# Token tiles of a four-layer hybrid backbone: another layout in memory, another queue, and their squares and norms one to two tiles ahead

## The edit

The token tiles are stored in memory as the partitions read them: each tile is an array of 128 x 8 x width. Only tile 0 is still loaded by SyncE. GpSimd issues the other four behind the eight modulation blocks (4 MB) and the first weight block. The wait of tile 1's load for the sixth modulation block is gone. The squares and the norm of tile 1 stand ahead of tile 0's modulation, those of tiles 2 and 3 behind the projection of tile 0, and those of tile 4 (context) behind the projection of tile 1.

```diff
@@ work_order
-    for n in range(2):
-        add(("cab", 0, n))
+    add(("cab", 0, 0))
+    for ti in (1, 2, 3):
+        add(("xload", 0, ti))
+    add(("cab", 0, 1))
+    add(("xload", 0, 4))
     ada_load()
     ada_load()
     add(("upad", 0))
     tl = tiles(0)
-    for c in range(NCH):
-        order.extend(stat(0, 0, c))
+
+    def stats(*which):
+        return [it for ti in which for c in range(NCH) for it in stat(0, ti, c)]
+
+    order.extend(stats(0))
     for b in range(8):
         add(("ada", 0, b))
         add(("adasum", 0, b))
     add(("amod", 0))
     before = {k: mods(0, ti) for k, ti in enumerate(tl)}
-    behind = {k: [it for c in range(NCH) for it in stat(0, ti, c)] for k, ti in enumerate(tl[1:])}
+    before[0] = stats(1) + before[0]
+    behind = {0: stats(2, 3), 1: stats(4)}
@@ build_program
-    xsT_d = din("xsT", [D, SPAN[0]])
-    xpT_d = din("xpT", [D, TP])
+    xt_d = {ti: din("x%d" % ti, [128, NCH, width(0, ti)]) for ti in range(4)}
+    xt_d[4] = din("xp", [128, NCH, TP])
@@ gpsimd_program
+                elif what == "xload":
+                    ti = it[2]
+                    pool.dma_start(out=XT[ti][:, :, 0:width(0, ti)], in_=xt_d[ti]).then_inc(*mark("x_in%d" % ti, by=16))
@@ sync_program
-            for ti in tiles(0):
-                nt = width(0, ti)
-                if ti == 1:
-                    w.wait_ge(*need("ada0_in5"))
-                src = xpT_d if ti == 4 else xsT_d[:, T0[ti]:T0[ti] + nt]
-                sp.dma_start(out=XT[ti][:, :, 0:nt], in_=src.rearrange("(c p) t -> p c t", p=128)).then_inc(*mark("x_in%d" % ti, by=16))
+            sp.dma_start(out=XT[0][:], in_=xt_d[0]).then_inc(*mark("x_in0", by=16))
@@ host
+def _tile(x):
+    return np.ascontiguousarray(x.T.reshape(NCH, 128, x.shape[0]).transpose(1, 0, 2))
```

More of the change, by code:

```diff
@@ L1479, in make_in_maps @@
         xs = xs[::-1] if c % 2 else xs
-        m["xsT"] = np.ascontiguousarray(xs[:SPAN[0]].T)
+        for ti in range(4):
+            m["x%d" % ti] = _tile(xs[T0[ti]:T0[ti] + width(0, ti)])
         xp = a["x_prompt"][2 * c:2 * c + 2].reshape(TP, D)
         xp = xp[::-1] if c % 2 else xp
-        m["xpT"] = np.ascontiguousarray(xp.T)
+        m["xp"] = _tile(xp)
         m["cvec"] = np.ascontiguousarray(np.stack([_fm(a["c"][b]), _fm(a["c_ctx"])], axis=2))
```

## What the kernel has to compute

```python
def rms_norm(x, g):
    x32 = x.astype(jnp.float32)
    y = x32 * lax.rsqrt(jnp.mean(x32 * x32, axis=-1, keepdims=True) + EPS)
    return y.astype(x.dtype) * g

def ada_params(cvec, w, b):
    m = jax.nn.silu(cvec) @ w + b
    return jnp.split(m, 3, axis=-1)          # shift, scale, gate

def modulate(x, g, shift, scale):
    return rms_norm(x, g) * (1 + scale[:, None]) + shift[:, None]

def conv_branch(h, w_in, dw_w, dw_b, ln_g, ln_b, w_out):
    a, b, z = jnp.split(h @ w_in, 3, axis=-1)
    u = a * jax.nn.sigmoid(b)
    u = lax.conv_general_dilated(u, dw_w[:, None, :], window_strides=(1,), ...) + dw_b
    u = layer_norm(u, ln_g, ln_b)
    u = jax.nn.silu(u) * jax.nn.silu(z)
    return u @ w_out

# each layer: x = x + gate * mixer(modulate(x, norm_g, shift, scale))
```

## Where the time went without the edit

| what | before |
| --- | --- |
| median of 3 runs | 2155.33 us |
| profiled execution, its time | 2154.84 us |
| its span, core 4 | 2153.8 us |
| SyncE issues the token loads (4 sample tiles, then the context tile) | 2.91 to 61.20 us, 61.25 to 65.19 us |
| tile 0 modulated on VectorE, from | 85.29 us |
| first projection matmul | 92.01 us |
| tanh of the context tile's first projection | 202.21 us |
| PE busy, 0 to 92 us | 6.64 us |
| PE busy, 92 to 215 us | 46.35 us, granted clock 0.64 |
| PE busy, 215 to 430 us | 177.33 us, granted clock 0.93, DMA share 0.78 |
| PE busy, 430 us to the end | 1561.76 us, granted clock 0.93 |

### Profiler output for the unedited kernel

The page is one execution under the profiler, slowest core; times in us unless marked ns, Lnnn a source line. Parts: engine busy times, 40 slices in busy tenths (PEclk is TensorE's granted clock), DMA queues, the critical chain, the costliest instruction groups (busy, mean ns, idle before and its releaser), DMA issues.

```text
span 2153.8 us, 56789 instructions; the slowest of 8 cores (2135.5 to 2153.8 us)
## 1 busy us (share of the span) xinstructions
PE 1792.1 (83%) x20272; PEld 1043.2 (48%) x20424; DVE 1007.1 (47%) x1995; ACT 1028.1 (48%) x2366; POOL 456.6 (21%) x712
## 2 busy tenths in 40 slices
PE   1124999378889999999999989975989999999996
PEld 1012555245546655566564535532545555555543
DVE  0112111077546756667683531106744666666735
ACT  1123333146565665556673433323655666666632
POOL 2000111143122223222230011014212222222300
PEclk9956999789989999999999999987989999999898
DMA  9414877751143123330231158663022222221213
GB/s 181 125 16 64 173 159 161 115 101 29 25 86 63 27 52 68 62 63 21 45 68 40 21 104 174 140 110 64 21 37 56 47 47 47 47 46 32 56 37 127
DMA packets 113518, 159.18 MB, mean 74 GB/s; under 512 B 24156, under 2 KB 87644, under 8 KB 111196
## 3 DMA queue, kind: packets, MB, share of 16 engines
q0 software_dynamic: 27168, 75.02, 21.2%
q1 hardware_dynamic: 86076, 80.51, 15.1%
HBM read 201.74 MB, written 22.99 MB: 104 GB/s over the span
## 4 chain that ended last, share of the span: by engine, by line
PE 72%; DMA 10%; ACT 6%; issue 5%; DVE 3%; SPq 2%; POOL 2%; ACTq 0%; DVEq 0%; POOLq 0%
PE PS L682 22%; PE PS L757 8%; PE PS L836 7%; PE PS L855 5%; PE PS L792 5%; PE PS L729 5%; PE PS L772 4%; PE PS L816 4%; DMA TR<-rs 3%; PE PS L827 3%; PE PS L864 3%; PE PS L825 2%; DMA ms<-MST 2%; DMA U<-us 2%; SPq L1299 2%
## 5 line engine op out<-in xcount | busy, mean ns | idle before, releaser
L1133 DVE TENSOR_REDUCE ST<-PS 128x1 f32<-128x896 f32 (+2 forms) x424 | 368.5, 869 | 327.2 <-PE PS L827 251.0
L1284 POOL TENSOR_TENSOR ST<-ST,POWS 128x1 f32<-128x1 f32 x424 | 230.7, 544 | 706.5 <-ACT P L1003 702.6
L1003 ACT ACTIVATE P<-PS,ST 128x896 bf16<-128x896 f32 (+2 forms) x424 | 351.7, 829 | 13.0 <-DVE ST L1133 11.0
L682 PE MATMUL PS<-HS,CAB 128*128 128x512 bf16 (+2 forms) x867 | 166.6, 347 | 91.8 <-ACT HS L898 87.7
L992 ACT ACTIVATE OS<-PS,ST 128x64 bf16<-128x64 f32 x424 | 133.5, 315 | 197.2 <-PE PS L855 167.1
L1142 DVE COPY PT<-PS 128x896 bf16<-128x896 bf16 (+2 forms) x424 | 214.6, 506 | 26.1 <-PE PS L855 23.0
L836 PE MATMUL PS<-IDB,P 128*128 128x128 bf16 x2264 | 204.0, 224 | 1.5 <-ACT P L1003 1.2
L836 PEld LDWEIGHTS PS<-IDB,P 128*128 128x128 bf16 x2264 | 128.5, 98 | 123.1 <-issue 111.6
L682 PEld LDWEIGHTS PS<-HS,CAB 128*128 128x128 bf16 x896 | 85.9, 100 | 166.6 <-issue 107.2
L898 ACT ACTIVATE HS<-T,MODS 128x256 bf16<-128x256 f32 (+5 forms) x176 | 80.7, 505 | 146.2 <-DVE T L1052 145.5
L1052 DVE SCALAR_TENSOR_TENSOR T<-X,AMOD,TR 128x512 f32<-128x512 f32 (+3 forms) x144 | 96.3, 701 | 115.1 <-DMA TR<-rs 115.1
(11 more groups left out here) (119 smaller groups left out, 2944.1 us busy)
## 6 DMA issues: line engine op xcount, KB each, us to landing
ADAW<-ada_w POOLq DMA_DIRECT2D x40, 512.0 KB, 6.7
U<-us SPq DMA_DIRECT2D x128, 135.0 KB, 4.7
NWP<-nwp POOLq DMA_DIRECT2D x16, 768.0 KB, 10.5
U<-up SPq DMA_DIRECT2D x64, 138.8 KB, 4.4
CAB<-cab POOLq DMA_DIRECT2D x16, 512.0 KB, 8.1
TM<-tm POOLq DMA_DIRECT2D x16, 480.0 KB, 7.4
U<-us SPq DMA_DIRECT2D x64, 75.0 KB, 4.8
ADA<-ada_w POOLq DMA_DIRECT2D x8, 512.0 KB, 21.1
```

Of the source, the lines that this page charges most:

```text
L682: ins = pe.matmul(bank(b, nt), lhsT=wt[:, c, col:col + 128], rhs=hid(ti, c, nt), start=(c == 0), stop=(c == NCH - 1))
L1003: act.activation(out=PB[k % 3][:, 0:nk], in_=PS[k % 2][:, lo:lo + nk], func=AF.Exp, bias=ST[k % 8][:, 1:2], scale=1.0, accum_out=ST[k % 8] ...
L1133: dve.tensor_reduce(out=ST[k % 8][:, 1:2], in_=PS[k % 2][:, lo:lo + key_count(unit)], axis=AX.X, op=ALU.max, negate=True).then_inc(*mark(" ...
L1284: pool.tensor_tensor(out=ST[k % 8][:, 3:4], in0=ST[k % 8][:, 2:3], in1=POWS[:, 0:1], op=ALU.pow).then_inc(*mark("inv", l, n, u))
```

## Measured

Change in run time: -2.8%.

The kernel became faster: the ratio of the times is 0.9715, with a 95% interval of 0.9638 to 0.9793. The executions after took 2091.30, 2099.38 and 2118.61 us, those before 2153.74, 2155.33, 2159.80 and 2159.92 us.

A forecast was written before the change was run, and what follows sets the result against it. TensorE, busy 53 of the first 215 us, was taken as held back by serial norm chains; savings of 28 and 48 us sum to 76, less 3 given back: 2082 us, 8 times in 10 between 2062 and 2103.

The forecast's parts named there:

- two terms: Before the context tile's tanh: tile 0's earlier modulation saves 28 us, the later tiles' rounds of squares and norms 48 us.
- two serial chains: At the start: tile 0's norm waiting on SyncE's token loads, and a full norm round for each later tile; TensorE starves.
- Tile 0 is modulated at 57 us: VectorE's first modulation comes at 57 us instead of 85.29, as SyncE writes the norm near 44; saves 28 us.
- the way to end slower: GpSimd's four token loads delay each other and tile 1's squares hold everything until all are in: 2165 us; slower 0.02.
- The later tiles' rounds save 48 us: Tiles 1 to 4: rounds of 15.6 us and 62 us moved ahead, leaving only squares serial; saves 48 us.
- the broadcasts land behind other work: Later tiles' norms: moved ahead, their broadcast reads are hidden, leaving only the squares on ScalarE and TensorE serial.
- 8.5 and 5: Squares left serial, in us: about 8.5 for tiles 2 and 3 behind the first projection, 5 for tile 4 behind the second.
- 3 us are given back later: Lost to loads falling into a denser start and to two TR buffers making SyncE wait before the first convolution inputs: 3 us.
- may take longer beside the remaining token loads: Tile 0's norm write and broadcast read, about 9 us for tile 1 before, may be slowed by loads; no size given.

## Review

### Why the prediction was right about the path and too high on one of its two terms

The kernel before took 2157.6 us (the middle of its executions), the kernel after 2099.4, where 2082 with a range of 2062 to 2103 was forecast. The direction held and the range held the time, though one of the three executions after, 2118.6 us, lies above it. Of the forecast gain of 73 us, 58 us came by these middles and 63.5 us in the two profiled executions.

The main cause of the measured gain is the order of the squares and norms. Before, each of the last four tiles in turn stood through a full round of squares, sums, power, write and broadcast read while TensorE waited. The new order alone, with the old loads, brought the end of that stage (the tanh of the context tile's first projection) from 202.2 to 161.0 us, 41.2 us earlier. The other 22.6 us of the 63.9 come from the loads. The new layout with all loads still on SyncE gave 4.1 us, which is within the spread of the cores; moving four of the five tiles to GpSimd's queue, where tile 1's load no longer waits for the sixth modulation block, gave another 18.5 us. The traces of the partial kernels are from another chip than those of before and after, but their times there say the same: against 2168.4 us before, the order alone took 2132.7, with the new layout 2120.2, and the loads alone 2148.2.

Point by point:

- TensorE starves at the start because of two serial chains (tile 0's norm held up on SyncE, and a full round of squares, sums, power, write and broadcast for each later tile), and both savings reach the end. Right: the tanh came 63.9 us earlier, the end 63.5 us.
- Tile 0 is modulated at 57 us, which saves 28 us. Right within 2 us: it came at 58.75 and saved 26.5 us. The way there was partly another, so some of that closeness is luck: SyncE wrote the norm at 24.2 us and not near 44, as tile 0 landed sooner as well, and then tile 1's squares, which wait for tile 1's load until 53.3 us, held tile 0 back. The forecast had named this hold as the way to end slower (2165 us). It did occur, with 31 us of waiting on ScalarE, but cost nothing at the end: with the squares left where they were, tile 0 started at 46.9 us and tile 1 still only at 92.2 us.
- The later tiles' rounds save 48 us. This is the term that was too large; it measured 37.3 us (tile 0's modulation to the tanh: 116.9 us before, 79.6 after). The step that failed is that "the broadcasts land behind other work". For tile 1 this was not so. Its norm was written in 12.0 us and read back in 15.6 us, against 1.4 and 7.4 us before, beside 3.0 MB of GpSimd's loads in 13 us, and VectorE idled for 7.35 us until it landed. With 4.5 MB of loads held back until then, the two transfers took 4.2 and 4.9 us and that wait was gone. With the order alone, whose later norms travel after the loads, the rounds saved 44.5 us. So the collision accounts for about 7.3 us of the missing 10.7. Another 1.2 us is that the squares and sums left on the path took 9.4 and 5.3 us rather than 8.5 and 5. The modulations and projections themselves, which the forecast took as unchanged, took 57.5 us instead of 54.7. The largest part of these 2.8 us is tile 1's. Its projection came after TensorE had stood idle for 14.0 us, began at a granted clock of 0.5 (1.2 GHz, the lower of two levels) and had a mean of 0.61; before, after 17.0 us idle, it also began at 0.5 and had a mean of 0.72. The three make 11.4 us, since the forecast had rounded its own saving down by 0.7.
- 3 us are given back later. Not seen: from the tanh to the end it is 1951.6 us before and 1952.0 after, with the same DMA share (0.36 and 0.35) and granted clock (0.93). The middles over the eight cores are 1945.5 and 1946.4 us.

The forecast had the collision in its argument, as a possibility ("may take longer beside the remaining token loads"), and put it at tile 0, where it turned out to be hidden. It belonged to tile 1: the change brought tile 1's norm forward to 60 us, into the time of the loads. The new loads alone, with the old order, had the same slow norm (11.6 and 13.8 us).

The Trainium skill, page DMA: Bandwidth & Descriptors, section Queues, rings and completion order, says that descriptors of one ring are consumed in order, while an engine takes turns, packet by packet, between the rings of different queues. The traces agree. The 2 KB norm write took 44.2 us when it stood behind SyncE's own loads in one queue, 8.6 and 12.0 us when the loads were on GpSimd's queue, and 4.2 us with no bulk load beside it. By that rule a second queue removes the wait behind the backlog and leaves the share of a busy engine, which is what the move bought (18.5 us) and what it did not (7.35 us). The Trainium skill, same page, section Issuing engines are not separate DMA queues, adds that DMAs issued by different engines all run on the same 16 DMA engines and interleave. The trace agrees: those engines were full from 60 to 73 us, nearly all of it with GpSimd's queue (103.2% against 0.9%).

### What to carry to other kernels

When serial rounds through memory (statistics written out and broadcast back) leave TensorE idle, first move their start ahead of the work before them; here that order alone was worth 41 of 64 us. Then look at what else uses the DMA engines in the new place of each small transfer: a 2 KB write behind megabytes in the same queue landed 44.2 us later, after them all, and even on its own queue it took three times as long beside a full load (12.0 against 4.2 us). Bulk loads that nobody needs soon are better issued after the small transfer that somebody waits for: here that brought the end of the stage 3.5 us earlier, though what it is worth for the whole kernel was not measured on one chip.

### What was not expected of the hardware

- A small transfer is stretched much by bulk loads on another queue. The 256 KB broadcast read took 4.9 us with no bulk load beside it, and 13.8 and 15.6 us beside GpSimd's loads; the 2 KB write 4.2 against 12.0 us.
- The layout in memory set how long SyncE was held by a load, and not for every load. With each partition's data in rows of at most 2 KB, tile 0's load was issued in 0.43 us, but that of tile 3 held SyncE for 27.4 us and the context tile's for 3.9 us. With each partition's data in one piece and all five tiles on SyncE, none took more than 1.3 us, and the last was out at 36.5 us, 30.0 us of that a wait for a modulation block. Why tile 3's issue in particular took so long is not shown.
- Tile 0 landed after 14.7 us instead of about 34 with the new layout, and its squares began as early (16.9 us) when all loads stayed on SyncE. This moved tile 0's modulation by only 4 us as long as its norm stayed behind the loads in the same queue.
- A denser start cost the later stages nothing: DMA share 0.68 instead of 0.48 up to the tanh, and the rest of the kernel within 1 us in the middle of the cores.
